# A decoder trunk with a mixture of experts: one load and one group of products moved in the expert stage, turns moved and unread products added in the router stage

## The chip, the cores and the metric

TensorE (PE) does the products and the transposes, ScalarE (ACT) mostly moves results out of PSUM, VectorE (DVE) does the elementwise work and the token routing, and SyncE (SP) issues nearly all transfers into SBUF.

## The reference

One layer, 256 tokens of width 2048, float32. Four mixers in parallel, a projection back, cross-attention into 256 memory tokens, then a mixture of 32 experts of which each token uses two, taken inside its best group of eight:

```
x = x + concat(window attention, convolution, latent attention, state space) @ W_out
q = rms_norm((h @ wq) per head);  k, v from the memory            # 4 heads of 128
probs = softmax(q k^T * 128**-0.5);  x = x + (probs v) @ wo       # cross-attention
h = rms_norm(x)
g_idx  = argmax(h @ w_group + b_group);  g_w = softmax(...)[g_idx]
e_log  = (h @ w_expert + b_expert)[group g_idx]                   # 8 of the 32
top_val, top_idx = top_k(e_log, 2);  gate = softmax(top_val) * g_w
for each chosen expert e of a token:
    hid = silu(h @ w_gate[e]) * (h @ w_up[e])                     # 2048 -> 512
    y  += gate * (hid @ w_down[e])                                # 512 -> 2048
x = x + y
```

Each expert has 12 MB of weights (gate, up and down of 4096 KB each), and all 32 are read.

## The kernel before, in words

The program of each engine is written out by hand, and semaphores order the engines. Up to the end of the cross-attention, every result in PSUM is a task with a name and a number: `task_order` lists them, task n lies in bank n % 8, `fill` waits until the task eight numbers earlier was evicted (`psum_drained`) and `filled` counts the task as ready (`psum_filled`). The evictions, by ACT or DVE, follow the same list, so a place in the list is also a place in that order.

**The router stage.** The 256 tokens are two halves, n = 0 and n = 1. For each half TensorE turns the attention weights (`xp{n}0`, `xp{n}1`: eight transposes), which ACT evicts to `XPT`; it forms the values (`xo{n}`, in `cross_values`), which ACT evicts; then four output products `co{c}{n}`, one for each quarter of the model width, that DVE adds to the tokens. Each finished quarter is transposed (`hT{n}{c}`, in `turn_quarter`), evicted by ACT and multiplied with the router's weights (`route_quarter`, one quarter at a time into task `rl{n}`). DVE makes the choice of experts from `rl{n}`; `pos0` and `pos1` count positions from the choices. The order of all this on TensorE is the sequence of calls below `cross_turned(0)` and in lines 1137 to 1179. `keep_busy` is a helper that was there before: products whose result nobody reads.

**The expert stage.** Tokens of an expert are gathered by a product with a selection matrix into 32 slots (`gather`), transposed (`turn_rows`), multiplied with gate and up weights (`gate_up`, four calls of a quarter each), the hidden values folded (`turn_hidden`), then the down product (`down`), and the result is added to the tokens by a product with the weights of the slots (`combine`) and an addition on DVE. `straight` writes the order for one expert: combination of the expert before, gather for the next, turns, then the four `gate_up`. Experts 0 to 7 run as written-out code (`head`), expert 8 and any further block of slots run in a loop whose length is known only once the tables are there (task `tab`; in this input it runs once), and experts 9 to 31 as written-out code again (`main`).

**The transfers.** SP issues the weights in one order, each behind a wait that says its buffer is free. Experts 0 and 1 come in 1 MB pieces during the router stage (`first`), as space becomes free, one of 2 MB later. From expert 2 on each matrix is one load of 4096 KB into one of five buffers in turn (`whole`); `pieces_done` counts six for each expert: four when gate and up are done (two at the first half), one for each half of down. `main_load(0)` and `main_load(1)` are expert 10's gate and up matrices. They were issued before the loop on SP, and the loop issues the three loads of expert 9 (one pass here), into the buffers that expert 8 frees. Then comes the row of `main_load(2)` onwards.

Of the kernel before, what the change touches and what calls it, by code (L numbers as in the profile page):

```python
# [117 lines left out]
def task_order():  # L118
# [15 lines left out]
          "rl0"]  # L134
    t += ["xp10", "xp11", "xo1", "co01", "pos0", "co11", "hT10", "co21", "hT11", "hT12", "co31", "hT13", "rl1"]
# [37 lines left out]
STREAM = 2  # L173
# [55 lines left out]
def trunk(nc, inp, const_d, bucket_d, out):  # L229
    ctx = ExitStack()  # L230
    with ctx:
# [260 lines left out]
        def _(sp):  # L492
# [117 lines left out]
            for n in range(2):  # L610
                sp.wait_ge(head["pieces_done"], freed(HEAD_LOADS + n - 5, STREAM))
                main_load(n)
            sp.wait_ge(s["tables"], 1)
            n_reg = sp.value_load(n_blk[0:1, 0:1], min_val=2, max_val=TABLE)
            with sp.Fori(1, n_reg) as i:
                e = sp.value_load(blk_e[0:1, bass.ds(i, 1)], min_val=0, max_val=N_EXP - 1)
                for q in range(3):
                    sp.wait_ge(head["pieces_done"], tally(i, PPE, 4 if q < 2 else PPE))
                    d = LOOP_DOUBLES[q]
                    sp.dma_start(moe_double(d).rearrange("p (e k n) -> p e k n", e=1, k=KD if q < 2 else GC),  # L620
                                 whole_source(bass.ds(e, 1), q)).then_inc(head_in[d], 16)
            for n in range(2, MAIN_LOADS - 3):
# [54 lines left out]
        def _(pe):  # L677
# [421 lines left out]
            def cross_values(n):  # L1099
                pe.wait_ge(s["xl_p"], n + 1)  # L1100
                for i in range(2):
                    transposes(f"xp{n}{i}", [XL[:, n, 2 * i + h, P * kb:P * kb + P] for h in range(2) for kb in range(2)])
                wait_task(pe, f"xp{n}1")
# [5 lines left out]
                filled(mm)  # L1109
                wait_task(pe, f"xo{n}")  # L1110
# [36 lines left out]

            cross_values(0)
# [8 lines left out]
            turn_quarter(0, 2)  # L1157
            route_quarter(0, 1)
            cross_out(0, 3)
            route_quarter(0, 2)  # L1160
            turn_quarter(0, 3)
            route_quarter(0, 3)
# [15 lines left out]
            turn_quarter(1, 3)  # L1178
            route_quarter(1, 3)
# [158 lines left out]
            def straight(f, j, last, place, arrived_at):  # L1338
# [15 lines left out]
                if f is head and j == 1:  # L1354
                    wait_task(pe, "tab")
# [20 lines left out]
                for i in range(4):  # L1376
                    gate_up(f, j, i, j % 2, arrived_at, place[2 * (i // 2):2 * (i // 2) + 2])
# [69 lines left out]
        def _(act):  # L1447
# [242 lines left out]
            def drain_values(n):  # L1690
                wait_turn(act, f"xp{n}0")
                for i in range(2):
                    drain(f"xp{n}{i}", XPT[:, n, 4 * i:4 * i + 4, :], four(4))
                drain(f"xo{n}", XOT[:, :, P * n:P * n + P], four(4))
# [27 lines left out]
            drain("xq1", QX[:, 1, :])  # L1722
            drain_values(0)
# [14 lines left out]
            drain_turned(0, 3)  # L1738
            drain("rl0", RL[:, 0, :], cols=36)
# [904 lines left out]
```

## Time and profile before

| | |
|---|---|
| median of 3 runs | 1451.57 us (1451.51 to 1451.62) |
| profiled execution, its own time | 1452.96 us |
| its span, first to last instruction | 1451.2 us |
| TensorE busy | 1235.5 us (85%), mean granted clock 0.905 |
| VectorE busy | 608.0 us (42%) |
| ScalarE busy | 217.5 us (15%) |
| DMA, the main queue | 477.44 MB, 79.9% of 16 engines over the span |

The busy share of an engine is a mean over stages that have different limits, so the stages are to be read one by one. The mixers, up to about 440 us, hold TensorE; the router stage runs from there to about 540 us, the expert stage from there to the end. A wait in a row of the timeline stands in brackets as the idle time before the group and the instruction that ended it.

### The profile page before, as it was taken

The page shows a single profiled execution, that of the slowest core. Times are in us where ns is not written, and L with a number is a line of the kernel's source. Part 1 is how long each engine was busy: PE and PEld are TensorE (multiplying, and loading weights), DVE is VectorE, ACT ScalarE, POOL GpSimd, SP SyncE. Part 2 cuts the span into 40 slices and gives each one's busy share as a digit, 9 for nine tenths or more (in the row PEclk, how much of TensorE's full clock was granted, in tenths as well). Part 3 has the DMA queues.
Part 4 walks back from the last instruction along what each step waited for, and adds up shares of the span by engine and source line. Part 5 has one row for each costly group of instructions (what it writes and reads, how often), then busy time and mean ns, then how long its engine had stood idle before and what let it go on. Part 6 is the DMA issues. An engine that isn't in the chain of part 4 may idle for free.

```text
span 1451.2 us, 16062 instructions
## 1 busy us (share of the span) xinstructions
PE 1235.5 (85%) x6709; PEld 584.6 (40%) x6709; DVE 608.0 (42%) x1281; ACT 217.5 (15%) x460; POOL 15.6 (1%) x31
## 2 busy tenths in 40 slices
PE   6999999999999898888676887778788877787877
PEld 5885564665885543232222222222222222222222
DVE  4889999678453442332222122122212221222222
ACT  4211012373012311110000010000000100000001
POOL 4000000000000000000000000000000000000000
PEclk9999999999999999998877799898787978788898
DMA  9443452612447578999999999999999999999998
GB/s 292 153 147 135 140 203 109 222 61 87 174 176 267 222 271 348 433 430 432 431 429 430 394 433 431 430 429 430 431 432 431 430 432 431 432 430 431 428 428 323
DMA packets 62392, 478.83 MB, mean 330 GB/s; under 512 B 13493, under 2 KB 21045, under 8 KB 44784
## 3 DMA queue, kind: packets, MB, share of 16 engines
q1 hardware_dynamic: 61056, 477.44, 79.9%
q8 instruction: 54, 0.88, 0.2%
q0 software_dynamic: 864, 0.25, 0.2%
q10 hardware_dynamic: 400, 0.10, 0.0%
q14 instruction: 18, 0.15, 0.0%
HBM read 475.67 MB, written 2.11 MB: 329 GB/s over the span
## 4 chain that ended last, share of the span: by engine, by line
PE 57%; DMA 33%; DVE 5%; ACT 4%; issue 1%; DVEq 0%; SPq 0%; ACTq 0%
DMA ring<-in_moe_w_up_dram 22%; PE bank L1227 12%; PE bank L715 11%; DMA late_ring<-in_moe_w_up_dram 10%; PE bank L1262 7%; PE bank L736 6%; PE bank L1006 5%; PE bank L1248 3%; PE bank L1186 2%; PE bank L1116 2%; PE bank L997 2%; PE bank L1275 1%; PE bank L699 1%; PE bank L1082 1%; ACT hT L1466 1%
## 5 line engine op out<-in xcount | busy, mean ns | idle before, releaser
L1227 PE MATMUL bank<-ring,x_gathered 128*32 128x512 f32 x1216 | 266.9, 694 | 43.7 <-DMA late_ring<-in_moe_w_up_dram 27.5
L1227 PE MATMUL bank<-late_ring,x_gathered 128*32 128x512 f32 x832 | 215.8, 696 | 42.3 <-DMA ring<-in_moe_w_up_dram 40.9
L2552 DVE TENSOR_TENSOR tokens_out<-tokens_out,bank 128x512 f32<-128x512 f32 x240 | 148.6, 681 | 197.3 <-PE bank L1275 197.3
L2542 DVE SCALAR_TENSOR_TENSOR hidden<-hidden,bank 128x128 f32<-128x128 f32 x32 | 9.2, 288 | 363.8 <-ACT hidden L1773 363.8
L715 PE MATMUL bank<-ring,hT 128*128 128x512 f32 (+2 forms) x416 | 156.3, 536 | 3.4 <-ACT hT L1466 2.6
L1227 PEld LDWEIGHTS bank<-ring,x_gathered 128*32 128x32 f32 x1216 | 69.7, 125 | 138.8 <-issue 136.9
L1186 PE MATMUL bank<-x_tok,select 128*32 128x512 f32 x512 | 115.9, 1033 | 7.3 <-DVE select L2451 4.2
L715 PEld LDWEIGHTS bank<-ring,hT 128*128 128x128 f32 x416 | 78.6, 190 | 78.5 <-issue 67.0
L1262 PE MATMUL bank<-ring,hidden 128*32 128x512 f32 x560 | 93.8, 830 | 18.2 <-DVE hidden L2544 18.2
L1227 PEld LDWEIGHTS bank<-late_ring,x_gathered 128*32 128x32 f32 x832 | 56.3, 125 | 120.1 <-issue 119.4
L1275 PE MATMUL bank<-y_slots,weight_slots 32*128 32x512 f32 x496 | 72.3, 653 | 32.9 <-ACT y_slots L1778 21.7
L1248 PE MATMUL bank<-consts,gate_up 128*128 128x64 f32 x256 | 66.0, 402 | 25.2 <-ACT gate_up L1771 25.2
L736 PE MATMUL bank<-hT,ring 128*128 128x256 f32 x384 | 83.8, 380 | 1.4 <-issue 1.4
L1248 PEld LDWEIGHTS bank<-consts,gate_up 128*128 128x128 f32 x256 | 62.1, 327 | 52.6 <-issue 52.6
L736 PEld LDWEIGHTS bank<-hT,ring 128*128 128x128 f32 x384 | 72.6, 190 | 11.9 <-issue 1.5
L1262 PE MATMUL bank<-late_ring,hidden 128*32 128x512 f32 x416 | 65.7, 790 | 13.3 <-DVE hidden L2544 13.3
L1771 ACT ACTIVATE gate_up<-bank 128x512 f32<-128x512 f32 x32 | 19.1, 597 | 345.7 <-PE bank L1227 345.7
L2507 DVE TENSOR_TENSOR x_gathered<-bank,gain_cols 128x512 f32<-128x512 f32 x32 | 22.1, 692 | 101.4 <-PE bank L1212 101.4
L1275 PEld LDWEIGHTS bank<-y_slots,weight_slots 32*128 32x128 f32 x496 | 19.5, 183 | 110.9 <-DVE tokens_out L2552 59.4
L1262 PEld LDWEIGHTS bank<-ring,hidden 128*32 128x32 f32 x560 | 21.5, 144 | 75.8 <-issue 55.0
L2076 DVE SCALAR_TENSOR_TENSOR knT<-z_padded,param_cols,knT 128x256 f32<-128x256 f32 x120 | 47.6, 483 | 0.0
L1778 ACT ACTIVATE y_slots<-bank 128x512 f32<-128x512 f32 x31 | 18.5, 597 | 185.1 <-PE bank L1262 185.1
(436 smaller groups left out, 1188.3 us busy)
## 6 DMA issues: line engine op xcount, KB each, us to landing
ring<-in_moe_w_up_dram SPq DMA_DIRECT2D x19, 4096.0 KB, 40.2
ring<-in_moe_w_down_dram SPq DMA_DIRECT2D x16, 4096.0 KB, 29.5
ring<-in_moe_w_gate_dram SPq DMA_DIRECT2D x16, 4096.0 KB, 38.7
late_ring<-in_moe_w_down_dram SPq DMA_DIRECT2D x13, 4096.0 KB, 29.9
late_ring<-in_moe_w_gate_dram SPq DMA_DIRECT2D x12, 4096.0 KB, 39.2
late_ring<-in_moe_w_up_dram SPq DMA_DIRECT2D x10, 4096.0 KB, 38.5
ring<-in_w_in_dram SPq DMA_DIRECT2D x20, 1024.0 KB, 9.1
ring<-in_w_out_dram SPq DMA_DIRECT2D x16, 1024.0 KB, 5.7
```

What stands on the lines that cost most here:

```text
L715: mm = pe.matmul(b, lhs(i)[:, P * tt:P * tt + P], piece_view(key)[:, c, at:at + cols], start=i == 0, stop=i == n - 1)
L736: mm = pe.matmul(b[:, T * f:T * f + T], piece_view(key)[:, c, a:a + P], rhs(i), start=i == 0, stop=i == n - 1)
L997: mm = pe.matmul(b, OT[:, 4 * q + c, P * tt:P * tt + P], piece_view((f"wo{n}", q))[:, c, :], start=i == (1 if tt == 0 else 0) and c == 0, ...
L1006: mm = pe.matmul(b, rows(j), weights(j), start=j == 0, stop=j == 7)
L1116: mm = pe.matmul(b, XOT[:, k, P * n:P * n + P], piece_view(("co", c))[:, k, :], start=k == 0, stop=k == XA_H - 1)
L1186: mm = pe.matmul(rows_bank[SLOTS * c:SLOTS * c + SLOTS, :], SEL[:, tt, :], X[:, tt, :].rearrange("p (f k) -> p k f", k=KD)[:, 4 * c:4 * c ...
L1227: mm = pe.matmul(gu_bank[SLOTS * c:SLOTS * c + SLOTS, :], XGT[:, at, n % 4, n // 4, :], pieces[c % 2][:, FF * (n % 8):FF * (n % 8) + FF], ...
L1248: mm = pe.matmul(turn_bank[:, 64 * k:64 * k + 64], ff, FOLD, start=True, stop=True)
L1262: mm = pe.matmul(rows_bank[SLOTS * c:SLOTS * c + SLOTS, :], hidden_chunk(k), w[:, 512 * c:512 * c + 512], start=k == 0, stop=k == 3)
L1275: mm = pe.matmul(mix[c][:, :], SWT[r, tt, :], YS[r, :], start=True, stop=True)
L2076: ins = v.scalar_tensor_tensor(acc[:, c, :], z, tap, acc[:, c, :], ALU.mult, ALU.add)
L2552: ins = v.tensor_tensor(y, x, mix[c][:, :], ALU.add)
```

## The change

In the expert stage two things move. `main_load(1)` is issued behind SP's loop and no longer has a wait of its own; `main_load(0)` stays. And expert 1's four `gate_up` calls come first in its turn, ahead of the wait for `tab`, of expert 0's combination, of the gather for expert 2 and of the turns.

In the router stage the transposes of the attention weights leave `cross_values` and become `turn_weights_of`. For n = 0 they stand where they stood. For n = 1 they are called ahead of the last router product of the first half, `route_quarter(0, 3)`, and ahead of `rl0` in the list; on ACT their two evictions (`drain_weights(1)`) come ahead of that of `rl0`. A helper `keep_warm(name, n)` waits for the bank of a coming task and writes n unread products of 128x256 into it; it is called with one before `route_quarter(0, 1)`, with one behind the values of n = 1, and with two before `route_quarter(1, 3)`.

```
-    ... "hT02", "co30", "hT03", "rl0"]
-    t += ["xp10", "xp11", "xo1", "co01", ...]
+    ... "hT02", "co30", "hT03", "xp10", "xp11", "rl0"]
+    t += ["xo1", "co01", ...]

-            for n in range(2):
-                sp.wait_ge(head["pieces_done"], freed(HEAD_LOADS + n - 5, STREAM))
-                main_load(n)
+            sp.wait_ge(head["pieces_done"], freed(HEAD_LOADS - 5, STREAM))
+            main_load(0)
             sp.wait_ge(s["tables"], 1)
             ...                                   # the loop with expert 9's loads
+            main_load(1)
             for n in range(2, MAIN_LOADS - 3):

-            def cross_values(n):
+            def keep_warm(name, n):
+                pe.wait_ge(s["psum_drained"], TASK_NO[name] - 7)
+                for _ in range(n):
+                    pe.matmul(bank[TASK_NO[name] % 8][:, 0:256], ident, X[:, 0, 0:256], start=True, stop=True)
+
+            def turn_weights_of(n):
                 pe.wait_ge(s["xl_p"], n + 1)
                 for i in range(2):
                     transposes(f"xp{n}{i}", [XL[:, n, 2 * i + h, P * kb:P * kb + P] for h in range(2) for kb in range(2)])
+
+            def cross_values(n):
                 wait_task(pe, f"xp{n}1")
                 ...
                 filled(mm)
+                if n:
+                    keep_warm("co01", 1)
                 wait_task(pe, f"xo{n}")

+            turn_weights_of(0)
             cross_values(0)
             ...
             turn_quarter(0, 2)
+            keep_warm("co30", 1)
             route_quarter(0, 1)
             cross_out(0, 3)
             route_quarter(0, 2)
             turn_quarter(0, 3)
+            turn_weights_of(1)
             route_quarter(0, 3)

             cross_values(1)
             ...
             turn_quarter(1, 3)
+            keep_warm("pos1", 2)
             route_quarter(1, 3)

                 if f is head and j == 1:
+                    for i in range(4):
+                        gate_up(f, j, i, j % 2, arrived_at, place[2 * (i // 2):2 * (i // 2) + 2])
                     wait_task(pe, "tab")
                 ...
-                for i in range(4):
-                    gate_up(f, j, i, j % 2, arrived_at, place[2 * (i // 2):2 * (i // 2) + 2])
+                if f is not head or j > 1:
+                    for i in range(4):
+                        gate_up(f, j, i, j % 2, arrived_at, place[2 * (i // 2):2 * (i // 2) + 2])
                 turn_hidden(f, j)

             def drain_weights(n):                 # on ACT; was the first part of drain_values
                 wait_turn(act, f"xp{n}0")
                 for i in range(2):
                     drain(f"xp{n}{i}", XPT[:, n, 4 * i:4 * i + 4, :], four(4))

             drain_turned(0, 3)
+            drain_weights(1)
             drain("rl0", RL[:, 0, :], cols=36)
             drain_values(1)
```

## Rows read from the trace of the kernel before

**Rows 1.** By windows, expert stage: length, busy (instructions) by engine, PEclk, DMA share, GB/s.
```profile
576.00:806.00 230.00, 175.45 (x1112) 57.58 (x1108) 57.15 (x122) 19.62 (x40) 0.00 (x0) 0.82 1.00 430
...
568.00:578.00 10.00, 9.79 (x86) 2.93 (x78) 3.08 (x5) 1.12 (x3) 0.00 (x0) 1.00 0.60 226
800.00:820.00 20.00, 16.24 (x96) 5.73 (x100) 1.51 (x6) 0.87 (x2) 0.00 (x0) 0.67 0.87 360
```

**Rows 2.** Chain that ended last, near the end: start, us, what.
```profile
1360.95 40.20 DMA ring<-in_moe_w_up_dram
...
1401.28 8.59 PE bank L1227 x64
```

**Rows 3.** Timeline of SP's issues, 540 to 830: start, us, queue, line, what.
```profile
544.10 2.53 SPq L594 DMA_DIRECT2D late_ring<-in_moe_w_gate_dram  x4
...
561.81 0.33 SPq L498 DMA_DIRECT2D ring<-in_moe_w_down_dram  x1
574.42 0.33 SPq L512 DMA_DIRECT2D ring<-in_moe_w_down_dram  x1
...
601.34 0.33 SPq L512 DMA_DIRECT2D late_ring<-in_moe_w_down_dram  x1
...
768.01 0.37 SPq L620 DMA_DIRECT2D ring<-in_moe_w_up_dram  x1
...
811.51 0.34 SPq L512 DMA_DIRECT2D late_ring<-in_moe_w_down_dram  x1
...
821.70 0.33 SPq L512 DMA_DIRECT2D late_ring<-in_moe_w_up_dram  x1
```

**Rows 4.** Issue to landing, us, of the 561.81, 574.42, 601.34, 768.01, 821.70 issues.
```profile
ring<-in_moe_w_down_dram SPq DMA_DIRECT2D x1, 2048.0 KB, 10.4
...
ring<-in_moe_w_down_dram SPq DMA_DIRECT2D x1, 4096.0 KB, 12.1
...
late_ring<-in_moe_w_down_dram SPq DMA_DIRECT2D x1, 4096.0 KB, 15.7
...
ring<-in_moe_w_up_dram SPq DMA_DIRECT2D x1, 4096.0 KB, 33.7
...
late_ring<-in_moe_w_up_dram SPq DMA_DIRECT2D x1, 4096.0 KB, 22.6
```

**Rows 5.** Timeline of TensorE, router stage: start, us, line, what, idle before.
```profile
476.98 2.05 PE L1107 MATMUL bank<-ring,gain_rows 128*128 128x128 f32 x16 [0.99 <-ACT ring L1466]
...
483.69 3.60 PE L1116 MATMUL bank<-ring 128*128 128x512 f32 x8
...
501.98 1.08 PE L1132 MATMUL bank<-x_gathered,hT 128*128 128x36 f32 x8 [0.77 <-ACT hT L1466]
502.90 1.70 PE L699 MATMUL bank<-consts,ring 128*128 128x128 f32 x8
505.28 3.78 PE L1107 MATMUL bank<-ring,gain_rows 128*128 128x128 f32 x16 [0.69 <-ACT ring L1466]
509.74 5.51 PE L1116 MATMUL bank<-ring 128*128 128x512 f32 x8 [0.69 <-ACT ring L1466]
515.09 0.30 PE L1168 MATMUL bank<-y_slots,consts 128*128 128x32 f32 x2
```

**Rows 6.** Timeline of ACT, the eviction ahead of the last router product.
```profile
501.33 0.60 ACT L1466 ACTIVATE hT<-bank 128x512 f32<-128x512 f32 x1
```

**Rows 7.** By windows, router stage; the third last number is the granted clock.
```profile
504.00:505.00 1.00, 0.59 (x3) 0.19 (x1) 0.83 (x6) 0.80 (x2) 0.00 (x0) 0.50 0.00 0
```

**Rows 8.** Timeline of DVE, the last step of the first half's choice.
```profile
507.44 0.19 DVE L2416 TENSOR_TENSOR y_slots<-x_gathered 128x32 f32<-128x32 f32 x1
```

**Rows 9.** Timeline of TensorE, experts 0 and 1, and ahead of expert 9.
```profile
564.23 1.14 PE L1275 MATMUL bank<-y_slots,weight_slots 32*128 32x512 f32 x8 [0.77 <-issue]
...
570.72 3.64 PE L1227 MATMUL bank<-ring,x_gathered 128*32 128x512 f32 x32
...
795.14 1.12 PE L1212 MATMUL bank<-consts,x_slots 128*128 128x128 f32 x4
```

More of the change, by code:

```diff
@@ L133, in task_order @@
     t += ["xp00", "xp01", "xo0", "co00", "qxT1", "co10", "xl10", "xl11", "hT00", "co20", "hT01", "hT02", "co30", "hT03",
-          "rl0"]
-    t += ["xp10", "xp11", "xo1", "co01", "pos0", "co11", "hT10", "co21", "hT11", "hT12", "co31", "hT13", "rl1"]
+          "xp10", "xp11", "rl0"]
+    t += ["xo1", "co01", "pos0", "co11", "hT10", "co21", "hT11", "hT12", "co31", "hT13", "rl1"]
     t += ["pos1", "cnt", "tab"]
@@ L1688, in cross_exps, with drain_weights @@
                 exps(XL[:, n, :, :].rearrange("p h w -> p (h w)"), 4, T, 4 * n, "xl_exp")
-            def drain_values(n):
+            def drain_weights(n):
                 wait_turn(act, f"xp{n}0")
@@ L1693, in drain_values @@
                     drain(f"xp{n}{i}", XPT[:, n, 4 * i:4 * i + 4, :], four(4))
+            def drain_values(n):
                 drain(f"xo{n}", XOT[:, :, P * n:P * n + P], four(4))
@@ L1722, in _ @@
             drain("xq1", QX[:, 1, :])
+            drain_weights(0)
             drain_values(0)
```

## The prediction

> **What bounds the kernel now.** I read the view by windows first. From 576 to 806 us the DMA engines are busy all the time at 430 GB/s, while TensorE is busy 175 of 230 us [rows 1]. One whole expert matrix of 4096 KB (4.194 MB) therefore takes 4.194 / 0.430 = 9.75 us, and an expert three of them, 29.2 us. The chain that ended last agrees: at the end of the stage it still runs through a transfer of up weights, which lands at 1401.2 us after 40.2 us (most of it in the queue), and from there TensorE works to the end [rows 2]. So the end stands at a fixed distance behind the stream of weights, and a microsecond that the stream starts earlier, or a hole in it that closes, is a microsecond of the kernel. The same view shows two holes: 568 to 578 us (share 0.60) and 800 to 820 us (0.87) [rows 1].
>
> SP's timeline says why. After the 2 MB load at 561.81, SP issues nothing until 574.42, when the first half of expert 1's gate and up products is done; after the loop's loads near 768 it issues nothing until 811.51, when expert 9's gate and up products are done [rows 3]. Where a single transfer lands is its issue plus its time: the 2 MB load 561.81 + 10.4 = 572.2, the next one 574.42 + 12.1 = 586.5, expert 3's down matrix 601.34 + 15.7 = 617.0, expert 9's up matrix 768.01 + 33.7 = 801.7, expert 11's up matrix 821.70 + 22.6 = 844.3 [rows 3, 4]. A load into an idle queue thus costs 12.1 - 9.75 = 2.35 us of start.
>
> Ahead of that, the stream cannot begin before expert 0's first products free their buffers, and TensorE's row of small products in the router stage sets when that is. There it waits on evictions and runs part of the time at half clock [rows 5, 7].
>
> **The change, router stage.** Before: the last transposes of the first token half are evicted 501.33 to 501.93 [rows 6]; TensorE idles 0.77 us for it, does the router product (501.98), only then turns the second half's attention weights (502.90, 1.70 us), idles for their eviction, forms the values (505.28, 3.78 us), idles 0.69 us again, and starts the output product at 509.74 (5.51 us); the position product follows at 515.09 [rows 5]. The granted clock in this stretch is 0.50, which is 1.2 GHz [rows 7]; the same shapes in the first token half took 2.05 us for the values and 3.60 us for the output product [rows 5], which is 2.4 GHz.
>
> After: the eight transposes follow the first half's at about 501.1 and fill the 0.77 us of waiting; at 2.4 GHz they take about 1 us (half of 1.70, and a start) and end near 502.1. What they wait for, the normalised weights and two banks, is done some 6 us before. The router product runs to 503.1. ACT evicts the last turned quarter to 501.93, then two banks of weights at 0.6 us each, to 503.15. The values so start at 503.2 instead of 505.28: 2.1 us gained, whatever the clock. The small eviction of the router product now queues behind the two on ACT and ends near 503.3; VectorE needs it after its own scale, and its choice, at 507.44, is ahead of the position product in both orders [rows 8]: no cost.
>
> With the clock at 2.4 GHz the values end at 505.25, the output product starts 0.6 us later (eviction) and the position product at 505.85 + 3.45 = 509.3, against 515.09: a gain of 5.8 us. At the old clock it is 2.1 us; if the low spell only moves onto the output products, which never pause, it costs up to 0.8 us more, 1.3 us. I take 5.8: the row of idle that stood ahead of the fall is filled with real work, and the first token half, with the same values and an idle wait of 0.99 us ahead of them, ran at full clock [rows 5]. All that follows up to expert 0 is the same chain and moves along; the pieces of experts 0 and 1 are issued from steps of the same chain, and move too.
>
> The unread products are four of 128x256. One takes about 0.22 us (half of one of eight in the 3.60 us row [rows 5]); each stands in a wait for an eviction, like those of 0.69 and 0.77 us in the rows: nothing while the eviction is later, at most 4 x 0.22 = 0.9 us without that cover. Each is queued behind a wait for its bank, and the next products of the half stand behind it; the tasks that it asks for were evicted several us before, so it holds nothing up.
>
> The Trainium skill, "TensorE: Matmul & The Clock Gate", section "A second HAM failure mode: psum-queue depth-cycling", says that frequent short pauses between groups of products are enough to make the clock go up and down. By it the pauses left here (0.6 us behind the values) could still bring the fall; the sum would be that of the first rival. The trace has it both ways: low clock behind the idle 0.77 us, full clock behind the 0.99 us of the first half [rows 5].
>
> **The change, expert stage, products.** Expert 1's gate and up products move ahead of the wait for the tables, expert 0's combination, the gather for expert 2 and the turns. They then start where expert 0's down product ends, 0.77 us before 564.23, at 563.46, instead of 570.72 [rows 9]: 7.26 us earlier. What releases the load of 574.42 comes 3.6 us later (one half is the 3.64 us row [rows 9]), at about 567.1, before the 2 MB load lands at 572.2, so the hole (586.5 - 572.2 - 9.75 = 4.55 us) closes. The moved work comes behind it: combination, gather, turns; VectorE's additions start later but end when the next hidden product needs VectorE. TensorE no longer waits 0.77 us for the eviction of expert 0's result, so expert 1's end, and with it the release of 601.34 by expert 2's gate and up products, come about 0.65 us earlier, 600.7. That release is late next: a load issued at 600.7 into a queue just run dry lands at 600.7 + 12.1 = 612.8, while an unbroken stream would have it at 617.0 - 4.55 = 612.45. I take 617.0 - 612.75 = 4.25 us. Bounds: 4.55, and 2.6 if the low clock costs the products of experts 1 and 2 as much more as it did the values (3.78 - 2.05 = 1.7 us).
>
> **Expert stage, loads.** Expert 10's up matrix is issued behind the loop instead of ahead of it. The loop's loads wait for expert 8's products (768.0; all times of this part stand before the shifts of the other two); by then only expert 10's gate matrix is queued, landing at 801.7 - 3 x 9.75 = 772.45; a fresh load starts by 768.01 + 2.35 = 770.4, so the queue stays fed, with 2 us to spare. Expert 9's up matrix lands 9.75 us earlier, 792.0; TensorE is ready for it at 795.14 + 1.1 = 796.3 [rows 9] and, with the 9.8 us from the landing to the release before (801.7 to 811.51), frees the buffers by 806, while expert 10's up matrix is under way until 772.45 + 4 x 9.75 = 811.5. The load of 811.51 is thus queued over 5 us before the stream runs dry, and the hole closes. Unbroken, expert 11's up matrix is the seventh behind expert 10's gate matrix and lands at 772.45 + 7 x 9.75 = 840.7, against 844.3: 3.6 us; by the windows, (430 - 360) / 430 x 20 = 3.3 us [rows 1]. I take 3.5. TensorE comes to expert 10 only behind expert 9's down product, whose end released the load of 821.70, 10.2 us after 811.51 [rows 3]: at 806 + 10.2 = 816, when the matrix that was moved back has landed. Bound below: 0, if the queue dries at 772.45 instead.
>
> **Sum.** 5.8 + 4.25 + 3.5 = 13.55 us. The profiled execution took 1452.96 us, of which 1451.2 are the span: 1439.4. It stands 1.39 us above the median of the three runs, 1451.57; taken from that, 1438.0 us.
>
> **Rivals.** (1) The clock falls in the router stage all the same: 2.1 + 7.75 = 9.85, 1441.7 us (1442.5 with the spell on the output products). For it: it fell after 0.77 us of idle, and pauses are left. Against: the first half, same shapes, no fall. (2) The products' move brings less than the hole, since expert 2's products meet low clock and the queue runs dry near 600 us: 5.8 + 2.6 + 3.5 = 11.9, 1439.7 us; with both holes only half closed, 5.8 + 3.9 = 9.7, 1441.9 us. For it: the margin at 600 us is 0.3 us the wrong way. Against: TensorE's work there is the same, in another order. (3) The clock states of the last expert fall otherwise; the products of the expert before it took 8.6 us, against 2 x 3.6 = 7.2 at full clock [rows 2, 9]: 1.4 us either way, in two or three places. (4) Slower: the clock falls behind the router product and does not return until expert 0's first products. From 503.2 to 538.3 (544.1 - 5.8 [rows 3]) TensorE has, less some 4 us of waits (an estimate from the waits of rows 5), 31 us of work at full clock; at half clock it takes 31 us more, 1438 + 31 = 1469 us. It decides from 27 us of low clock on, at half a microsecond lost for each. Against: the spell before ended by itself in the long output product. (5) The change does nothing to the end because a later wait takes all of it: the stream would have to be bound by TensorE, which from 576 to 806 is idle a quarter of the time [rows 1].
>
> **Numbers.** Forecast with its own spread (1436.5 to 1440.0) 0.62; rival 1 0.20; rival 2 0.11; no more than 0.2% (2.9 us, about what can be told from no change) 0.04; slower 0.03. Rival 3 widens all of these. The range 1435.5 to 1443.0 leaves out about 0.15. Faster 0.93, same 0.04, slower 0.03.
>
> **What would show it.** The values of the second token half at about 503.2 and 2.05 us long; the position product near 509.3; the granted clock 1.00 from 500 to 520; the first stream loads near 538.3 instead of 544.1; no stretch under a share of 0.9 between 540 and 1390 us; expert 10's up matrix issued behind the loop's three. The prediction is wrong if the clock falls in the router half, or if a hole of over 2 us opens at another place of the stream.

## The result, and the profile after

| | before | after |
|---|---|---|
| median, beside each other | 1451.51 us (1450.40 to 1451.62, 5 runs) | 1444.81 us (1441.32 to 1445.15, 5 runs) |
| ratio of after to before | | 0.9948, 95% interval 0.9935 to 0.9962 |
| again, in the set of e9 below | 1451.53 us (1448.61 to 1457.67, 13 runs) | 1442.03 us (1440.55 to 1445.05, 6 runs) |
| its ratio | | 0.9939, 95% interval 0.9920 to 0.9957 |
| profiled execution, its span | 1452.96 us, 1451.2 us | 1444.81 us, 1442.9 us |
| TensorE busy, mean granted clock | 1235.5 us, 0.905 | 1223.2 us, 0.918 |

The kernel became 6.7 us faster in the first set of runs and 9.5 us in the second, by medians (7.5 and 8.9 us by the ratios); 1438.0 us was forecast (1435.5 to 1443.0), a gain of 13.55. The sign was right; 1444.81 lies 1.8 us above the range, and the 1442.03 of the second set inside it, 4.0 us above the forecast.

The router stage first, TensorE's timeline of after [rows 5]: start, us, line, what, idle before.

```profile
477.47 2.05 PE L1115 MATMUL bank<-ring,gain_rows 128*128 128x128 f32 x16 [0.99 <-ACT ring L1483]
...
501.54 1.04 PE L699 MATMUL bank<-consts,ring 128*128 128x128 f32 x8
502.47 1.08 PE L1142 MATMUL bank<-x_gathered,hT 128*128 128x36 f32 x8
503.64 2.02 PE L1115 MATMUL bank<-ring,gain_rows 128*128 128x128 f32 x16
505.50 0.60 PE L1103 MATMUL bank<-x_tok,consts 128*128 128x256 f32 x2
506.35 3.70 PE L1126 MATMUL bank<-ring 128*128 128x512 f32 x8 [0.25 <-ACT ring L1483]
509.88 0.30 PE L1181 MATMUL bank<-y_slots,consts 128*128 128x32 f32 x2
```

ACT's timeline there [rows 6], the two evictions of the turns in one row, and VectorE's last step of the first half's choice [rows 8].

```profile
502.45 1.08 ACT L1483 ACTIVATE ring<-bank 128x512 f32<-128x512 f32 x2
```

```profile
507.92 0.19 DVE L2437 TENSOR_TENSOR y_slots<-x_gathered 128x32 f32<-128x32 f32 x1
```

The turns (501.54) fill the wait for the eviction, the values take 2.02 us where they took 3.78, and the position product comes at 509.88; the choice, at 507.92, is ahead of it. This execution came 0.49 us later to the first half's values (477.47 against 476.98), so from there the gain is 515.09 - 509.88 + 0.49 = 5.7 us, where 5.8 was forecast.

The windows of after over the former holes [rows 1], and the second half's values [rows 7]; the third last number is the granted clock, the last two are the DMA share and GB/s.

```profile
504.00:505.00 1.00, 1.00 (x11) 1.00 (x11) 0.82 (x6) 0.00 (x0) 0.00 (x0) 1.00 0.55 180
562.00:572.00 10.00, 9.85 (x70) 2.43 (x62) 2.59 (x5) 1.14 (x3) 0.00 (x0) 1.00 1.04 444
790.00:810.00 20.00, 17.39 (x116) 5.52 (x108) 3.99 (x10) 2.04 (x4) 0.00 (x0) 0.91 1.01 433
```

SP's timeline of after [rows 3], and the time from issue to landing of the issues at 562.00, 593.53, 602.73 and 804.02 [rows 4].

```profile
538.89 2.53 SPq L594 DMA_DIRECT2D late_ring<-in_moe_w_gate_dram  x4
...
556.85 0.33 SPq L498 DMA_DIRECT2D ring<-in_moe_w_down_dram  x1
562.00 0.33 SPq L512 DMA_DIRECT2D ring<-in_moe_w_down_dram  x1
...
593.53 0.33 SPq L512 DMA_DIRECT2D late_ring<-in_moe_w_down_dram  x1
...
602.73 0.33 SPq L512 DMA_DIRECT2D ring<-in_moe_w_up_dram  x1
...
766.87 0.33 SPq L619 DMA_DIRECT2D late_ring<-in_moe_w_down_dram  x1
767.43 0.34 SPq L512 DMA_DIRECT2D ring<-in_moe_w_up_dram  x1
794.74 0.34 SPq L512 DMA_DIRECT2D late_ring<-in_moe_w_down_dram  x1
...
804.02 0.33 SPq L512 DMA_DIRECT2D late_ring<-in_moe_w_up_dram  x1
```

```profile
ring<-in_moe_w_down_dram SPq DMA_DIRECT2D x1, 4096.0 KB, 15.6
...
late_ring<-in_moe_w_down_dram SPq DMA_DIRECT2D x1, 4096.0 KB, 14.0
...
ring<-in_moe_w_up_dram SPq DMA_DIRECT2D x1, 4096.0 KB, 25.7
...
late_ring<-in_moe_w_up_dram SPq DMA_DIRECT2D x1, 4096.0 KB, 30.0
```

By the shares both holes are closed: 1.04 and 1.01 where there stood 0.60 and 0.87. The 2 MB load is followed by the next issue after 5.15 us instead of 12.61, expert 10's up matrix (767.43) is issued behind the loop's three (the last of them 766.87), and the release that came at 811.51 comes at 794.74. Expert 4's up matrix lands at 602.73 + 25.7 = 628.43 and expert 11's at 804.02 + 30.0 = 834.02, against 844.3 before. What the closed holes brought is less than their widths, though, and that is the first half of the answer.

The other half stands behind the stream. The chain that ended last of after, near the end (start, us, what) [rows 2], and the rows of before that answer to its last two.

```profile
1352.72 37.98 DMA ring<-in_moe_w_up_dram
1390.83 9.74 PE bank L1241 x64
...
1404.45 6.34 PE bank L1276 x32
...
1416.72 8.73 PE bank L1241 x64
```

```profile
1413.69 5.38 PE bank L1262 x32
...
1425.09 8.61 PE bank L1227 x64
```

The last whole up matrix lands 10.4 us earlier (1390.7 against 1401.1), but expert 30's gate and up products took 9.74 us instead of 8.59, its down product 6.34 instead of 5.38, expert 31's gate and up 8.73 instead of 8.61: 2.2 us of the gain went there. The granted clock over the down product (1404 to 1411 us) is 0.58 in after. From that landing to the end of the span it is 52.2 us, against 50.05.

**One execution by stages.** To see which differences belong to the change, I cut the profiled execution of every kernel at the same five marks: start of the first half's values, first load of the stream, landing (issue plus time to landing) of expert 4's, expert 11's and expert 30's up matrix, end of the span. All in us, to about 0.1; the kernels e1 to e12 are described below.

```
                             router  expert 4  expert 11  expert 30   tail
before                        67.1     92.4      207.8      556.9     50.1
e2 products only              67.1     87.9      208.8      557.2     49.8
e3 loads only                 64.5     92.7      205.6      556.8     52.3
e5 before + 40 unread         64.0     90.8      208.1      556.7     52.3
e1 router only                61.4     91.0      208.2      557.0     50.2
after                         61.4     89.5      205.6      556.7     52.2
e9 after, again               61.4     87.5      205.6      557.9     49.3
e6 after + 40 unread          61.4     88.5      205.5      558.2     54.9
e4 after, no unread           62.0     89.2      205.5      556.7     50.6
e10 after, no unread, again   61.9     90.5      205.5      556.8     52.3
e7 no unread, two first       61.4     87.4      205.5      557.9     51.0
e8 e7 + 40 unread             61.4     87.5      205.5      558.3     52.6
e11 no unread, 12 short       61.4     87.8      205.5      558.3     49.0
e12 no unread, 8 short        63.4     87.3      205.5      558.1     49.2
```

Each row ahead of its marks has some 477 us that the change does not touch (475.99 to 479.13). Before to after the five differences are 5.7, 2.9, 2.2, 0.15 and -2.1, less the 0.49 of the later start: 8.3 us, the difference of the spans.

### The profile page after: what moved, and what is told of

Read it like the earlier page. It is cut to its first block, busy times and chain, and to the rows that moved or that the text cites. A ratio compares the mean times of both kernels' runs of the same rounds, so it can differ in the third digit from the quotient of the medians.

```text
span 1442.9 us, 16078 instructions
## 1 busy us (share of the span) xinstructions
PE 1223.2 (85%) x6717; PEld 580.2 (40%) x6717; DVE 607.9 (42%) x1281; ACT 217.2 (15%) x460; POOL 15.3 (1%) x31
## 4 chain that ended last, share of the span: by engine, by line
PE 57%; DMA 32%; DVE 5%; ACT 4%; issue 1%; SPq 0%; DVEq 0%; ACTq 0%
DMA ring<-in_moe_w_up_dram 19%; PE bank L1241 12%; PE bank L715 10%; DMA late_ring<-in_moe_w_up_dram 8%; PE bank L1276 7%; PE bank L736 5%; PE bank L1006 5%; PE bank L1200 3%; PE bank L1262 3%; DMA late_ring<-in_moe_w_down_dram 2%; PE bank L1126 2%; DMA ring<-in_w_in_dram 2%; PE bank L1289 2%; PE bank L997 2%; PE bank L1082 1%
## 5 line engine op out<-in xcount | busy, mean ns | idle before, releaser
L1241 PE MATMUL bank<-ring,x_gathered 128*32 128x512 f32 x1216 | 263.1, 689 | 55.9 <-DMA late_ring<-in_moe_w_up_dram 32.6
L1241 PE MATMUL bank<-late_ring,x_gathered 128*32 128x512 f32 x832 | 210.8, 683 | 36.9 <-DMA ring<-in_moe_w_up_dram 35.6
L1276 PE MATMUL bank<-ring,hidden 128*32 128x512 f32 x560 | 90.9, 808 | 18.2 <-DVE hidden L2565 18.2
```

The source lines that it names most:

```text
L1241: mm = pe.matmul(gu_bank[SLOTS * c:SLOTS * c + SLOTS, :], XGT[:, at, n % 4, n // 4, :], pieces[c % 2][:, FF * (n % 8):FF * (n % 8) + FF], ...
L1276: mm = pe.matmul(rows_bank[SLOTS * c:SLOTS * c + SLOTS, :], hidden_chunk(k), w[:, 512 * c:512 * c + 512], start=k == 0, stop=k == 3)
```

## The experiments

Twelve runs, three groups of four, each group on one chip beside the kernel before. Theory A of the first group: the router part works as forecast, each move closes its hole, and what is missing went to late landings and to the clock of the last experts. The texts name their rivals.

**e1, the router stage alone.** The changed kernel with both moves of the expert stage undone:

```
-            main_load(0)                      # and main_load(1) behind the loop
+            for n in range(2): ... main_load(n)
-                if f is head and j == 1: for i in range(4): gate_up(...)   # ahead of wait_task("tab")
+                (all four gate_up behind the turns for every expert)
```

> The changed kernel without its two moves in the expert stage. Theory A (the terms add, and their sizes are those that the landings of the two traces show): the position product 5.7 us closer to the first half's values than before, the hole near 570 and the one near 810 as before, the last whole up matrix lands 5 to 6 us earlier; 1446.0 us, give or take 2 for the clock of the last experts. Rival B (the later holes take up a shift of the start): last up matrix under 3 us earlier, 1449 us or more.

Measured: 1445.93 us (1445.48 to 1448.37, 7 runs), ratio 0.9970 (0.9959 to 0.9981), beside 1450.99 of before; 5.1 us by medians. Its windows and timeline show the full clock all through the stage:

```profile
500.00:530.00 30.00, 29.60 (x142) 18.39 (x140) 15.41 (x68) 8.09 (x22) 0.00 (x0) 1.00 0.79 297
```

```profile
508.40 0.30 PE L1181 MATMUL bank<-y_slots,consts 128*128 128x32 f32 x2
```

So the router part works by itself, and both holes stay. The first of them is 3.4 us here, though, where it was 4.55 in before: the load behind the 2 MB one lands 13.2 us behind it, not 14.3.

**e2 and e3, one move each, added to the kernel before.** e2 takes expert 1's `gate_up` ahead, e3 moves `main_load(1)` behind the loop; the router stage is that of before in both.

```
e2: +  if f is head and j == 1: for i in range(4): gate_up(...)     # ahead of wait_task("tab")
e3: -  for n in range(2): ... main_load(n)        # ahead of the loop
    +  main_load(0)                               # main_load(1) behind the loop
```

> The kernel before with expert 1's gate and up products moved alone. Theory A: the hole near 570 closes, but the stream runs thin again where expert 2's products release the next loads; expert 4's up matrix lands 3.0 us earlier; 1448.5 us, give or take 2. Rival B (the forecast's size): 4.25 us earlier, 1447.2. Rival C (it needs the router's moves to gain): under 1 us, 1450.5 or more.

> The kernel before with expert 10's up matrix issued behind the loop alone. Theory A: the landing 1.4 us late that stands inside the hole near 810 is not part of the hole and stays in the stream at some place; expert 11's up matrix lands 2.2 us earlier; 1449.3 us, give or take 2. Rival B (the forecast's size): 3.6 us earlier, 1448.0.

Measured: e2 1449.22 us (1446.52 to 1453.14, 12 runs), ratio 0.9993 (0.9984 to 1.0002); e3 1449.47 us (1447.48 to 1451.43, 11 runs), ratio 0.9984 (0.9973 to 0.9994). Each closes its own hole: in e2 the load behind the 2 MB one is issued 5.15 us after it, at 566.41, and in e3 the stretch that had a share of 0.87 is full:

```profile
800.00:820.00 20.00, 17.39 (x114) 6.07 (x114) 7.07 (x15) 2.45 (x5) 0.00 (x0) 0.91 1.01 434
```

```profile
508.73 3.70 PE L1116 MATMUL bank<-ring 128*128 128x512 f32 x8 [0.69 <-ACT ring L1466]
512.26 0.30 PE L1168 MATMUL bank<-y_slots,consts 128*128 128x32 f32 x2
```

Alone, the moves bring 1.8 and 1.5 us by medians (1.0 and 2.3 by the ratios), and e2's interval still holds no change. By the table, e3 gains the 2.2 us up to expert 11's up matrix that its theory A names. e2's stream gains 4.5 us up to expert 4's up matrix, more than either theory says, and loses 1.0 of it again up to expert 11's: a late landing (last section) that stands ahead of the first mark in before (at 607.3) comes behind it in e2 (at 739.5). e3's timeline shows something that was not expected: its router stage, instruction for instruction that of before, has a shorter low spell (the output product takes 3.70 us here, 5.51 in before [rows 5]), and the position product follows at 512.26 instead of 515.09. So where the spell lies differs between executions of the same instructions.

**e4, the changed kernel without its four unread products.**

```
-    keep_warm("co01", 1)    -    keep_warm("co30", 1)    -    keep_warm("pos1", 2)
```

> The changed kernel without the four unread products. Theory A (the moved turns fill the idle time that stood ahead of the fall of the clock): granted clock 1.00 from 500 to 520, same time as the changed kernel, 1444.8 us, give or take 1. Rival B (the unread products hold the clock): 0.50 somewhere from 495 to 515, the position product 2 to 4 us later, 1447 to 1448.5 us.

Measured: 1442.31 us (1441.16 to 1444.98, 5 runs), ratio 0.9944 (0.9932 to 0.9957); 1.5 us under the bounds of theory A. The clock stays up through the values and the position product, so the unread products are not needed for that. TensorE's timeline of e4:

```profile
494.57 1.08 PE L1140 MATMUL bank<-x_gathered,hT 128*128 128x36 f32 x8 [0.47 <-ACT hT L1479]
...
505.34 3.70 PE L1124 MATMUL bank<-ring 128*128 128x512 f32 x8 [0.69 <-ACT ring L1479]
...
524.99 1.08 PE L1140 MATMUL bank<-x_gathered,hT 128*128 128x36 f32 x8 [0.77 <-ACT hT L1479]
...
528.28 3.28 PE L1205 MATMUL bank<-x_tok,consts 128*128 128x256 f32 x10
```

The same products (L1205 there) in after:

```profile
525.07 1.03 PE L1103 MATMUL bank<-x_tok,consts 128*128 128x256 f32 x4
526.00 1.08 PE L1142 MATMUL bank<-x_gathered,hT 128*128 128x36 f32 x8
...
529.09 2.40 PE L1209 MATMUL bank<-x_tok,consts 128*128 128x256 f32 x10
```

In after no idle time stands ahead of the router product at 526.00, and ten records behind it take 2.40 us; in e4 0.77 us of idle stands there, and they take 3.28. With the unread products the router stage has its shortest length in four profiles of four, without them in three of six (the table). That the pair at 525.07 makes this difference is not shown: no run has it alone, and ten profiles are few. From the position product to this last router product it is 16.12 us in after and 16.11 in e4: the pair costs nothing.

**e5 and e6, 40 unread products in waits of the last two experts,** added to before (e5) and to after (e6): 20 ahead of expert 30's gate and up, 3 ahead of its hidden turns, 4 and 3 around its down product, 10 ahead of the last combination. The kernel before took 1451.51 us beside these and the next two.

```
+            def warm_tail(b, n):
+                for _ in range(n):
+                    pe.matmul(b[:, 0:256], ident, X[:, 0, 0:256], start=True, stop=True)
```

> The kernel before with 40 unread products of 128x256 in the waits of the last two experts (20 ahead of expert 30's gate and up products, 3 and 4 around its turn, 3 and 10 around its combination). Theory A (the clock of the last experts took 2 us of the change's gain): granted clock 1.00 through expert 30's and 31's products; from the landing of expert 30's up matrix to the end of the span 48.9 us instead of 50.05, where the last down matrix becomes the bound; 1449.8 us. Rival B (the end hangs on the transfers, not on the clock): unchanged, 1451 us.

> The changed kernel with the same 40 unread products. Theory A: the same 48.9 to 49.3 us from that landing to the end, instead of 52.2; 1441.5 us; 8 to 10 us under the kernel before with the same products, where the change without them gained 6.7. Rival B: unchanged, 1444.8 us, and 6.7 apart.

Measured: e5 1455.54 us (1452.46 to 1457.44), ratio 1.0031 (1.0020 to 1.0043); e6 1446.60 us (1443.86 to 1449.00), ratio 0.9967 (0.9954 to 0.9980). Neither became shorter than without (1451.51 and, in the first set, 1444.81); that expectation fell. They are 8.9 us apart, which lies inside the 8 to 10 of theory A, but also inside the 6.7 to 9.5 of the kernels without these products. The chain of e6 shows how (start, us, what; 40 records are 20 products):

```profile
1386.76 8.63 PE bank L1295 x40
1395.40 7.00 PE bank L1241 x64
...
1407.38 3.57 PE bank L1276 x32
...
1413.52 4.51 PE bank L1295 x20
...
1419.47 7.05 PE bank L1241 x64
```

The clock did stay up: 7.00 us for gate and up, 3.57 for down, 7.05 for the last gate and up, against 9.74, 6.34 and 8.73 in after. But one product of 128x256 takes 8.63 / 20 = 0.43 us, not the 0.22 on which I had sized the groups (a product leaves two records, and 0.22 is the price of one), and the 20 ended 4.7 us behind the landing (1390.74, issue plus time). Every other group outran its wait as well: the ten took 4.51 us in a wait that was 2.56 us (1412.65 to 1415.21) in after. Expert 31's gate and up start 2.75 us later than in after (1419.47 against 1416.72).

**e7, expert 2's gate and up products moved ahead as well; e8, the same with the 40 unread products.** Both without the four unread ones.

```
-                if f is head and j == 1:
+                if f is head and j in (1, 2):
                     for i in range(4): gate_up(...)
                 ...                               # and not once more behind the turns
```

> The changed kernel without its four unread products, and with expert 2's gate and up products also moved ahead of the combination, the gather and the turns. Theory A (the stream still runs thin because expert 2 releases its buffers late): the landing that follows expert 3's up matrix comes 9.7 us behind it instead of 10.3, expert 4's up matrix 0.6 us earlier; 1441.7 us against 1442.3 without this move. Rival B (these 0.6 us have another cause): no difference, 1442.3. Rival C (the next expert pays for the delayed gather): a new hole, 1443 or more.

> The kernel of e7 with the 40 unread products of the last experts added. Theory A: e7's stream and the short end, 1440.3 us, the fastest so far. Rival B (each only moves the clock's fall to another place): no faster than e7, 1441.7 us.

Measured: e7 1445.35 us (1441.86 to 1447.41, 6 runs), ratio 0.9958 (0.9946 to 0.9970); e8 1445.61 us (1443.45 to 1449.24, 8 runs), ratio 0.9967 (0.9956 to 0.9978). Expert 2's release then comes 8.2 us before the stream would run dry instead of 3.6, and the landing that it leads to follows 9.7 us behind the one before it instead of 10.4. By theory A that is the whole of what the edit can bring, 0.6 us, and the time does not show it: e7's median is 3.0 us above that of e4, on another chip, and these intervals are wider than 0.6. It lies where rival C had put it, but rival C's new hole is not in the trace: no landing from expert 2's release on comes over 10.6 us behind the one before it. e8 was not the fastest: its 40 products ran past the landing as in e6, and its tail is 52.6 us.

**e9 to e12: after and e4 once more on one chip, and e4 with fewer unread products in the last waits** (4 ahead of expert 30's gate and up, then 1, 2, 1 and 4; e12 without the first 4).

```
+                    warm_tail(gu_bank, 4)     # ahead of expert 30's gate and up; e11 only
                     ...
+                    warm_tail(rows_bank, 1)   # ... then 2, 1 and 4 in the later waits; e11 and e12
```

> The changed kernel once more, beside the same without its four unread products (next run) on one chip. Theory A (the unread products cost and bring nothing; their two earlier medians, 1444.81 and 1442.31, differ by the clock of the last two experts): from the first half's values to the first stream load 61.4 us, the values of the second half to the position product 6.2 us; median 1443 to 1445, within 0.2% of the next run's. Rival B (the unread products hold the chain up): 1 to 2.5 us slower than the next run, and its stretch from values to first load that much longer.

> The changed kernel without its four unread products, again. Theory A: 61.4 to 62.0 us from the first half's values to the first stream load, as with them; median 1442 to 1445. Rival B: 1 to 2.5 us faster than the run before it, in the router stage.

> As the run before, with 12 unread products of 128x256 (0.44 us each by the earlier trace) in five waits of the last two experts, each group shorter than the wait that it stands in (4 in 1.8 to 5.8 us ahead of expert 30's gate and up, 1 in 0.81, 2 in 1.01, 1 in 0.72, 4 in 2.60). Theory A (the last experts lose 1 to 2 us to the low clock, and the 40 products of e5 and e6 lost it again because 20 of them ran 4.5 us past the landing): down product of expert 30 at 3.64 us and no more than 33.9 us from the landing of expert 30's up matrix to the last turn of the hidden values (35.5 in the changed kernel); last quarter of expert 31 waits for its transfer; median 1441.5 to 1442.8, the spread under 2 us. Rival B (unread products in a wait delay what follows, whatever their number): 0.5 to 2 us slower than the run before.

> As the run before, without the 4 in the wait ahead of expert 30's gate and up products. Theory A: gate and up of expert 30 stay at 8.4 to 9.7 us, since the long wait ahead of them is as it was, but its down product takes 3.64 us instead of 5.3 to 6.3: 33.9 us or less from landing to last turn, median 1442 to 1443. Rival B: no better than without any, 1443 to 1445.

Measured, beside 1451.53 of before: e9 1442.03 us (1440.55 to 1445.05, 6 runs), ratio 0.9939 (0.9920 to 0.9957); e10 1444.48 (1442.22 to 1446.87, 6 runs), 0.9948 (0.9930 to 0.9966); e11 1443.71 (1439.87 to 1447.31, 8 runs), 0.9948 (0.9930 to 0.9965); e12 1442.48 (1440.30 to 1443.31, 6 runs), 0.9934 (0.9917 to 0.9952). The changed kernel and e4's changed places against the earlier groups, so the rival (the unread products hold the chain up) is out: the four cost nothing that these runs show. e11's median is 0.9 us above what its theory A allowed, and its runs spread over 7.4 us where under 2 were expected.

e9 is the changed kernel itself, and its profiled execution, 1441.22 us, is 3.6 us shorter than that of after. Its chain near the end, and TensorE's timeline around expert 1 in e9 and then in after [rows 9]:

```profile
1390.19 9.40 PE bank L1241 x64
...
1403.42 3.69 PE bank L1276 x32
```

```profile
553.44 1.92 PE L1276 MATMUL bank<-ring,hidden 128*32 128x512 f32 x16 [1.01 <-DVE hidden L2565]
```

```profile
553.28 3.50 PE L1276 MATMUL bank<-ring,hidden 128*32 128x512 f32 x16 [1.01 <-DVE hidden L2565]
```

The same instructions in the same order: expert 0's down product takes 3.50 us in its first half in after and 1.92 in e9, expert 30's down product 6.34 and 3.69. In e9 all releases from there on come 1.6 us earlier, counted from the first load of the stream, and expert 4's up matrix lands 87.5 us after that load instead of 89.5. Of these 2 us some 1.5 are a late landing, which comes ahead of that mark in after (at 618.8) and behind it in e9: up to expert 30's mark, counted from the same load, e9 is only 0.8 us ahead.

The low spell need not stand in expert 0's down product. In e4, which has that product at full clock, it is expert 1's that takes 5.3 us instead of 3.6:

```profile
573.55 5.34 PE L1272 MATMUL bank<-ring,hidden 128*32 128x512 f32 x32 [1.03 <-DVE hidden L2561]
```

In e12 the short groups do what those of e6 were meant to do; its timeline at expert 30:

```profile
1392.53 9.58 PE L1237 MATMUL bank<-ring,x_gathered 128*32 128x512 f32 x64 [5.93 <-DMA ring<-in_moe_w_up_dram]
1402.03 0.70 PE L1291 MATMUL bank<-x_tok,consts 128*128 128x256 f32 x2
...
1405.97 3.64 PE L1272 MATMUL bank<-late_ring,hidden 128*32 128x512 f32 x32
```

The groups of 1, 2, 1 and 4 end by the time of what they stand ahead of, the down product takes 3.64 us, and the tail is 49.2 us. But e9 has a tail of 49.3 without them, and in e11 the four in the long wait did not shorten the 9.9 us of gate and up: by its landing (1390.46) and the 9.89 us of its row it is no better than e12's 9.58. By medians no one of the four kernels is better than another; whether the short groups hold the clock in every execution would take more profiles than one each.

## Why the prediction was wrong

In the profiled pair two terms of the sum were too large, the products' move (4.25 us forecast, 2.9 measured) and the loads' move (3.5 and 2.2), and 2.1 us were lost behind the stream, where the sum had nothing. The router term came out in that pair, but not in the mean.

**What bounds it: right.** The stream of weights sets the end. Whatever came earlier in the router stage came earlier in the stream, and both holes closed: by windows of 10 us, after has no share under 0.97 from 540 to 1390 us, and the first stream load is issued at 538.89 (538.3 forecast). Neither of the signs that the forecast named for its being wrong came, a fall of the clock in the router half or a new hole of over 2 us: what failed is the size of its terms.

**Router stage, 5.8 us: right for the profiled pair (5.7), too large for the median.** The step "at the old clock it is 2.1 us" against "5.8" treated the long low spell of before as a property of the kernel. In the four kernels with the old router stage that stretch took 67.1, 67.1, 64.5 and 64.0 us, 65.7 in the mean; in the four with the whole new one 61.4 each time. The mean gain is 4.3 us; e1 measured 5.1 by medians. e5 has the old order and no low spell at the values at all (its first half's values start at 478.74):

```profile
506.52 2.05 PE L1107 MATMUL bank<-ring,gain_rows 128*128 128x128 f32 x16 [0.80 <-ACT ring L1481]
...
512.80 0.30 PE L1168 MATMUL bank<-y_slots,consts 128*128 128x32 f32 x2
```

From the first half's values to the position product it takes 34.06 us, against 38.11 in before and 32.41 in after. So of the 5.7 us only 1.65 are the order of the work, where "2.1 us gained, whatever the clock" was forecast; 4.05 are the clock, which an execution of the old order can also have. With the turns moved it stayed up there in ten profiles of ten, with the old order in one of four.

**Unread products: their price was half the true one (0.22 against 0.43 us), their cost still nothing,** since each group stands in a wait of 0.5 to 0.8 us (0.47, 0.69 and 0.77 in e4). Their worth, if they have any, was not in the place for which they were costed: without them the stage took 61.4, 61.4, 61.4, 61.9, 62.0 and 63.4 us, with them 61.4 in all four, and the excess of e4 lies at 528.28, behind the last wait. The Trainium skill, "TensorE: Matmul & The Clock Gate", section "A second HAM failure mode: psum-queue depth-cycling", reports a kernel in which frequent short pauses of TensorE between groups of products make its clock go up and down; the forecast's first rival rested on the same pauses. The runs agree with it here in part: behind the 0.77 us of that wait the clock fell in three profiles of six (e12's window 530 to 535 us has 0.60), behind the 0.69 us of e4's values it did not.

**The products' move, 4.25 us: this term failed.** It measured 2.9 in the profiled pair, and 3.2 as a mean (91.7 us to expert 4's up matrix in four kernels without the move, 88.5 in eight with it alone). Even of the 3.2 not all is the move's: a late landing stands ahead of that mark in all four without the move and in three of the eight with it, and with the late landings taken out of both it is about 2.4. Two steps were off. First, "the hole (586.5 - 572.2 - 9.75 = 4.55 us) closes": the release came where it was forecast (562.00; 567.1 less the 5.2 us by which the stream starts earlier), but from the first load of the stream to the landing behind the 2 MB load it is 38.7 us (577.60 - 538.89) against 42.4 before (586.52 - 544.10): 3.7, not 4.55. The 2 MB load lands where it did (28.2 us behind the first load, 28.1 before), but the load behind it follows by 10.5 us (577.60 - 567.15) and not by the 9.75 of the forecast, although it was issued 5.1 us ahead. Some 0.8 us of the hole thus stays; 38.5 to 39.0 us stands in every profile with the move, and why is open. The hole itself was that of one execution, too: 5.0 us in e3 and 4.55 in before, where expert 0's down product ran in part at the low clock, but 3.4 in e1 and 2.9 in e5, where it did not. Second, the release by expert 2's products, "late next" in the forecast, was costed at 0.3 us. It came 3.6 us before the stream ran dry, and its load landed 10.38 us behind the one before it instead of 9.7 (593.53 + 14.0 = 607.53): 0.65. The late landing, a little longer in after (11.25 us against 11.1), takes the remaining 0.2. Low spells in the down products ahead of that release set the second step: in e9 and e12, without any, the release came 5.3 and 5.1 us ahead and its load 9.7 us behind; in after, with expert 0's down product slow, and in e4, with expert 1's, it came 3.6 and 3.3 us ahead and the load 10.4 and 10.3 behind. Rival 2 named this place (the queue runs dry near 600) with 2.6 us, and gave it 0.11.

**The loads' move, 3.5 us: this term failed too,** at 2.2 in the pair and 2.7 as a mean (208.2 us in four kernels with the hole, 205.5 in ten without, within 0.2 us of each other whatever their clock did). I took the term from the landings and from the window 800 to 820 us [rows 1], as if all of their excess were the hole. One of the landings there (11.07 us behind the one before it, at 774.98 + 37.8 = 812.8) cannot be the hole, since its load was issued 27 us before the one ahead of it landed; it is of a kind that recurs through every trace, and none of the orders tried here removes it. After has it at 814.6, 11.3 us behind, and e3, with this move alone, at 800.5. 1.3 us of the 3.5 were that landing. Its issue in before, and the time to its landing:

```profile
774.98 0.33 SPq L620 DMA_DIRECT2D late_ring<-in_moe_w_down_dram  x1
```

```profile
late_ring<-in_moe_w_down_dram SPq DMA_DIRECT2D x1, 4096.0 KB, 37.8
```

**Behind the stream nothing was forecast but a spread of 1.4 us "in two or three places": it was the third rival, and took 2.1 us.** Expert 30's down product alone took 3.6, 5.3 or 6.3 us in the nine profiles without unread products near the end (before 5.3, after 6.3, e9 3.6). That is the clock and not the change: e9 is the same kernel as after. The times go with the idle time ahead of expert 30's gate and up products, though not in one direction: 4.9 to 5.1 us of idle in before, e1 and e2 (gate and up then 8.4 to 8.6, down 5.3), 5.7 to 5.8 in after, e3 and e10 (9.7 to 9.8, 6.3), 6.4 in e9 (9.4, 3.6), 1.8 to 2.0 in e4 and e7 (8.8, 3.6). A mean over such profiles (51.1 us in five of the changed kernel or e4 and e7, 50.6 in the four others) leaves 0.5 us against it.

**The sum, mended.** 4.3 + 3.2 + 2.7 are 10.2; the stretch from expert 11 to expert 30 is 0.7 us longer in the kernels with both moves (557.7 in the mean of nine against 556.9), the tail 0.5: 9.0 us, between the 6.7 and 9.5 of the medians. The 0.7 is no loss of its own: it is the late landing that comes ahead of expert 4's mark in some profiles and behind expert 11's in others, so that it stands in the 3.2 with the other sign. These are means of four to ten profiles, one for each run, and the old router stage alone spreads over 3.1 us among its four, so the 9.0 is rough. What was wrong is then the size of terms: a late landing and the start of a load were counted into the holes, and one profiled execution was read as the kernel. That execution had its long spells in the router stage and at the hole, a shorter one in the tail, and stood 1.4 us above the median, which I took off as a constant; that these 1.4 us were part of the very spells that the change removes is likely by the table, and not shown.

What stays open: why the low spells fall where they do in one execution and not in the next of the same kernel, why the changed kernel's two medians lie 2.8 us apart when those of before agree, and what the recurring late landings are.

## What to carry to other kernels

A gain that comes from a clock spell is worth its mean over executions, not its length in the one trace at hand; take a second profile, or bound the term by the rows with and without the spell, before adding it at full length. The hole that such a spell has widened is to be bounded in the same way. Before counting all the excess of a stretch as the hole that an edit closes, look whether the same excess recurs where there is no hole. Size unread products by their own measured time, and keep each group shorter than the wait that it stands in: in e6 the clock stayed up and the time was lost all the same.

## What the runs showed of the hardware

**Late landings.** In a full stream of 4096 KB loads the landings follow each other 9.7 us apart, but about every 186 to 218 us one comes 10.7 to 11.4 us behind the one before it (before: at 607.3, 812.8, 1030.4 and 1235.9 us; after: 618.8, 814.6, 1020.1 and 1225.6). In some profiles the excess is split: in e7 and e9 it comes as three of 10.0 to 10.6 us, 20 to 30 us apart. No edit of these runs moved them away; their cause was not tried.

**How far ahead a load was queued.** The load that expert 2's products release followed the landing before it by 9.7 us wherever it was issued 5.1 us or more before that landing (eight profiles), by 10.1 to 10.7 us when 3.3 to 3.9 us before (five), by 11.5 us when 0.6 us before (e10). In the forecast a queue counted as fed until it is empty. No single lead holds for every load: the one behind the 2 MB load followed it by 10.2 to 10.5 us in after, e7 and e10 with a lead of 5.1 to 5.3 us, and by 9.7 in e4, e9 and e12 with 7.4.
